# State-space steps: rotated inputs and scans in PSUM, two state buffers, outputs of two steps together

### What does this kernel compute?

```python
def ssm_mixer(u, a_re, a_im, log_dt, b_re, b_im, c_re, c_im, d_skip, w_glu):
    u32 = u.astype(f32).reshape(B, L, N_SSM_GROUPS, SSM_GROUP)     # 512 tokens, 64 groups of 16
    ...                                        # ab = exp(lam * dt), bb = (ab - 1) / lam * b
    bu_re = jnp.einsum('blgc,gnc->blgn', u32, bb_re)               # 64 states a group
    bu_im = jnp.einsum('blgc,gnc->blgn', u32, bb_im)
    _, _, s_re, s_im = lax.associative_scan(_scan_combine, (a_re_t, a_im_t, bu_re, bu_im), axis=1)
    y = (jnp.einsum('blgn,gcn->blgc', s_re, c_re) - jnp.einsum('blgn,gcn->blgc', s_im, c_im)
         + d_skip.reshape(N_SSM_GROUPS, SSM_GROUP) * u32)
    g = jax.nn.gelu(y)
    hg = g @ w_glu
    return hg[..., :SSM_WIDTH] * jax.nn.sigmoid(hg[..., SSM_WIDTH:])
```

### What does the change do?

The two multiplied inputs are added in place, in PSUM, instead of in `z_re` and `z_im`; the scans run in PSUM too, and so do two of the products of the rotation back. The states alternate between two buffers in SBUF. `outputs_pair` makes 128 rows of outputs of two steps at once, in four column groups, and stands at the end of every second step, ahead of the next inputs; inputs now wait for `state_done` of the step that used the PSUM buffer before. `bu_read` is gone. A row of chunk numbers moves over the rotary permutation, and for that the constants are placed differently and are 128 columns wider.

```diff
-        s_re, s_im = att[:, 5120:5632], att[:, 5632:6144]
+        s_buf = [(att[:, 5120:5632], att[:, 5632:6144]), (att[:, 7168:7680], att[:, 7680:8192])]
...
-        tmp_s, chunk_no = att[:, 7168:7680], att[:, 7680:7680 + CHUNKS]
+        chunk_no = cst[:, 452:452 + CHUNKS]
...
                 own.wait(m_im)
-                m_sum = own.mark(tt(zr, zr, u_im, ALU.add))
+                m_sum = own.mark(tt(u_im, zr, u_im, ALU.add))
                 own.wait(m_re)
-                tt(zi, zi, u_re, ALU.subtract).then_inc(bu_read, 1)
+                m_dif = own.mark(tt(u_re, zi, u_re, ALU.subtract))
                 if n + 1 < STEPS:
                     angles(n + 1)
                 own.wait(m_sum)
-                for z in (z_re, z_im):
-                    if z is z_im:
-                        dve.wait_ge(bu_read, n + 1)
-                    for h, v in enumerate(HALVES):
+                for z in (u_im, u_re):
+                    if z is u_re:
+                        own.wait(m_dif)
+                    for h in range(2):
                         mag = scol[:, 0, 2 * n + h:2 * n + h + 1].broadcast_to([P, CHUNKS])
-                        m_z = own.mark(dve.tensor_tensor_scan(z[:, v], mag, z[:, v], 0.0, ALU.mult, ALU.add))
-                    if z is z_re:
+                        m_z = own.mark(dve.tensor_tensor_scan(z[:, h], mag, z[:, h], 0.0, ALU.mult, ALU.add))
+                    if z is u_im:
                         m_zre = m_z
                 if n % 2 and n > 2:
                     gelu((n - 3) // 2)
-                if n:
-                    dve.wait_ge(ssm_y, 2 * n)
+                if n >= 2:
+                    dve.wait_ge(ssm_y, 4 * (n // 2))
+                sr, si_ = (v.rearrange("p (h j) -> p h j", h=2) for v in s_buf[n % 2])
                 own.wait(m_zre)
-                own.mark(tt(s_re, z_re, c, ALU.mult))
+                m_a = own.mark(tt(sr, u_im, cc, ALU.mult))
                 own.wait(m_z)
-                m_a = own.mark(tt(s_im, z_im, c, ALU.mult))
-                m_b = own.mark(tt(tmp_s, z_im, s, ALU.mult))
+                m_b = own.mark(tt(si_, u_re, cc, ALU.mult))
                 own.wait(m_a)
-                m_c = own.mark(tt(z_re, z_re, s, ALU.mult))
+                m_c = own.mark(tt(u_im, u_im, ss, ALU.mult))
                 own.wait(m_b)
-                own.mark(tt(s_re, s_re, tmp_s, ALU.subtract))
+                m_d = own.mark(tt(u_re, u_re, ss, ALU.mult))
                 own.wait(m_c)
-                own.link(tt(s_im, s_im, z_re, ALU.add))
+                own.mark(tt(si_, si_, u_im, ALU.add))
+                own.wait(m_d)
+                own.link(tt(sr, sr, u_re, ALU.subtract))
                 dve.nop().then_inc(state_done, 1)
...
                 if m >= 2:
-                    pe.wait_ge(bu_read, m - 1)
+                    pe.wait_ge(state_done, m - 1)
...
-            def outputs_step(m):
-
-                k = m // 2
-                pe.wait_ge(state_done, m + 1)
-                if m % 2 == 0 and k >= 2:
+            def outputs_pair(k):
+
+                pe.wait_ge(state_done, 2 * k + 2)
+                if k >= 2:
                     pe.wait_ge(gelu_done, k - 1)
                 x_k = tiles[:, 8 + k, :].rearrange("p (j e) -> p e j", e=2)
-                half = []
-                for h in range(2):
-                    q = 2 * (m % 2) + h
-                    ch = slice(32 * q, 32 * q + 32)
+                quarter = []
+                for q in range(4):
+                    ch, (re, im) = slice(32 * q, 32 * q + 32), s_buf[q // 2]
                     y = o_ps[ch, k % 2, :].rearrange("p (j e) -> p e j", e=2)
-                    half.append((ch, y, s_re[:, h * CHUNKS:(h + 1) * CHUNKS], s_im[:, h * CHUNKS:(h + 1) * CHUNKS]))
-                for ch, y, re, im in half:
+                    h = slice(q % 2 * CHUNKS, (q % 2 + 1) * CHUNKS)
+                    quarter.append((ch, y, re[:, h], im[:, h]))
+                for ch, y, re, im in quarter:
                     pe.matmul(y[:, 0], cb_st[ch, k], x_k[ch, 0], start=True, stop=False)
...
             for m in range(STEPS):
-                for n, u in enumerate(range(done, units_by(m))):
+                for u in range(done, units_by(m)):
                     one_pair(("sg" if u < 16 else "pg" if u < 32 else "pi", 0), u % 16 // 4, u % 4)
-                    if n == 0 and m + 1 < STEPS:
-                        inputs_step(m + 1)
                 done = units_by(m)
-                if m:
-                    outputs_step(m - 1)
-            pe.wait_ge(bu_read, STEPS - 1)
+                if m and m % 2 == 0:
+                    outputs_pair(m // 2 - 1)
+                if m + 1 < STEPS:
+                    inputs_step(m + 1)
+            pe.wait_ge(state_done, STEPS - 1)
             one_pair(("pi", 0), 1, 0, ps=s_ps)
             one_pair(("pi", 0), 1, 1, ps=s_ps)
-            outputs_step(STEPS - 1)
+            outputs_pair(STEPS // 2 - 1)
             one_pair(("pi", 0), 1, 2, ps=s_ps)
             one_pair(("pi", 0), 1, 3, ps=s_ps)
-            pe.wait_ge(bu_read, STEPS)
+            pe.wait_ge(state_done, STEPS)
```

More of the change, by code:

```diff
@@ L38 @@
 C_Q, C_KV, C_KR, C_G = 4352, 4864, 5376, 5440
-CONST = {"ident": 0, "perm": 128, "mask": 256, "block": 512, "invf": 514, "icnt": 515, "sign": 579, "end": 580}
+CONST = {"ident": 0, "mask": 128, "block": 384, "invf": 386, "icnt": 387, "sign": 451, "perm": 452, "end": 452 + 256}
 PARAM_LAYOUT = [("pre", 32), ("post", 32), ("sub", 2), ("qn", 8), ("kvn", 8), ("gain2", 16), ("pscale", 8),
@@ L94, in shape_constants @@
     for m in range(P):
-        c[m ^ 32, 128 + m] = 1.0
-        c[m, 579] = -1.0 if (m % 64) < 32 else 1.0
+        c[m ^ 32, 452 + m] = 1.0
+        c[m, 451] = -1.0 if (m % 64) < 32 else 1.0
     q, k = np.arange(P)[:, None], np.arange(P)[None, :]
[L98 to L102, removed]
+    c[:, 128:256] = np.where(k > q, 0.0, -1e30)
+    c[:, 256:384] = np.where(k <= q, 0.0, -1e30)
+    c[:64, 384] = 1.0
+    c[64:, 385] = 1.0
+    c[:, 386] = (np.float32(10000.0) ** (-(np.arange(0, 64, 2, dtype=np.float32)) / np.float32(64)))[np.arange(P) % 32]
     for g, w in enumerate(WINDOWS):
-        c[:, 515 + 16 * g:515 + 16 * g + 16] = w / np.minimum(np.arange(16) + 1, w)
+        c[:, 387 + 16 * g:387 + 16 * g + 16] = w / np.minimum(np.arange(16) + 1, w)
     return c
@@ L218, in build_program @@
         tiles_flat = tiles[:, :, :].rearrange("p k n -> p (k n)")
-        ident, perm = cst[:, 0:128], cst[:, 128:256]
-        band = cst[:, 256:512]
+        ident, perm = cst[:, 0:128], cst[:, 452:580]
+        band = cst[:, 128:384]
         pos_i, angle, turns = att[:, 8192:8704].bitcast(I32), att[:, 8192:8704], att[:, 8704:9216]
@@ L259, in build_program @@
         ca_st = tiles_flat[:, 2048:4096].rearrange("p (k r n) -> p k r n", k=8, r=2)
-        cb_st = cst[:, 256:512].rearrange("p (k n) -> p k n", k=8)
+        cb_st = cst[:, 128:384].rearrange("p (k n) -> p k n", k=8)
         gates_p = att[:, 4096:8192].rearrange("p (k n) -> p k n", k=8)
@@ L336, in build_program @@
         ssm_exp, ssm_e0 = sem("ssm_exp"), sem("ssm_e0")
-        turns_done, ang_done, trig_done, bu_done, bu_read = (sem(k) for k in (
-            "turns_done", "ang_done", "trig_done", "bu_done", "bu_read"))
+        turns_done, ang_done, trig_done, bu_done = (sem(k) for k in (
+            "turns_done", "ang_done", "trig_done", "bu_done"))
         state_done, ssm_y = sem("state_done"), sem("ssm_y")
@@ L1225, in _ @@
             dve.tensor_copy(ident_b[:], ident)
-            dve.tensor_copy(mask_b[:], cst[:, 384:512]).then_inc(ready, 1)
+            dve.tensor_copy(mask_b[:], cst[:, 256:384]).then_inc(ready, 1)
             def trig_tables():
@@ L1231, in trig_tables @@
                 own.link(dve.tensor_copy(turns, pos_i))
-                own.link(ts(angle, turns, cst[:, 514:515], None, ALU.mult))
+                own.link(ts(angle, turns, cst[:, 386:387], None, ALU.mult))
                 for i, t in enumerate((sin_t, cos_t)):
@@ L1239, in trig_tables @@
                     own.link(ts(t[:], t[:], i * TWO_PI / 4, PI_SAFE, ALU.add, ALU.min))
-                    ts(t[:], t[:], -PI_SAFE, None if i else cst[:, 579:580], ALU.max,
+                    ts(t[:], t[:], -PI_SAFE, None if i else cst[:, 451:452], ALU.max,
                        *(() if i else (ALU.mult,))).then_inc(trig_in, 1)
@@ L1497, in _ @@
                 for g in range(2):
-                    ins = ts(bd_g[:, r, :, g, :], bb[:, r], cst[:, 512 + g:513 + g], None, ALU.mult)
+                    ins = ts(bd_g[:, r, :, g, :], bb[:, r], cst[:, 384 + g:385 + g], None, ALU.mult)
             ins.then_inc(ssm_tp, 1)
@@ L1514, in _ @@
                         dst = c_st[:, 4 * i:4 * i + 4].rearrange("p t r (q g c) -> p t r q g c", q=4, g=2)[:, :, r, :, g, :]
-                        ins = ts(dst, src, cst[:, 512 + g:513 + g], 1.0 - 2.0 * r, ALU.mult, ALU.mult)
```

(7 more changed lines are left out.)

### What did one profiled run look like?

One profiled execution on the slowest core, in us unless ns is written; L12 is line 12 of the kernel. 1 busy time (PEld: TensorE's weight loads), 2 busy tenths in 40 slices (PEclk: granted clock), 3 DMA queues, 4 the chain that ended last, 5 costly groups with the idle time before them and its releaser, 6 DMA issues. The chain is left out here.

```text
span 2702.0 us, 34745 instructions
## 1 busy us (share of the span) xinstructions
PE 2618.2 (97%) x12578; PEld 2095.2 (78%) x12578; DVE 1436.1 (53%) x1962; ACT 939.0 (35%) x1898; POOL 1179.9 (44%) x860
## 2 busy tenths in 40 slices
PE   8999999999999899999999999899999999999997
PEld 6787887877787678788787778778777778788885
DVE  6453136458622735313745863285899996210534
ACT  5233224226422423322422642242455433322321
POOL 6552452442444445245244244434333456454542
PEclk9999999999999999999999999999999999999998
DMA  5342342241433334234234143343222323433321
GB/s 181 101 128 65 94 132 63 79 120 48 164 99 95 107 104 129 63 101 125 63 86 113 48 166 100 93 147 103 86 80 85 134 85 110 156 96 94 106 93 77
DMA packets 253114, 278.18 MB, mean 103 GB/s; under 512 B 22848, under 2 KB 239552, under 8 KB 250560
## 3 DMA queue, kind: packets, MB, share of 16 engines
q1 hardware_dynamic: 247424, 231.77, 29.1%
q10 hardware_dynamic: 5568, 44.74, 4.2%
HBM read 246.06 MB, written 20.97 MB: 99 GB/s over the span
## 5 line engine op out<-in xcount | busy, mean ns | idle before, releaser
L578 POOL TENSOR_TENSOR w_lo<-w_raw,w_hi 128x512 fp32r<-128x512 f32 x856 | 1179.7, 1402 | 1480.8 <-ACT w_hi L591 1480.3
L1827 PE MATMUL gemm_ps<-act_hi,w_hi 128*128 128x512 f32 x2720 | 1080.6, 397 | 48.0 <-DVE act_lo L1037 36.2
L1829 PE MATMUL gemm_ps<-act_hi,w_lo 128*128 128x512 f32 x2720 | 1063.0, 391 | 0.0
L1828 PE MATMUL gemm_ps<-act_lo,w_hi 128*128 128x512 f32 x2720 | 1062.8, 391 | 0.0
L591 ACT CAST w_hi<-w_raw 128x512 fp32r<-128x512 f32 x856 | 486.5, 618 | 1285.5 <-PE gemm_ps L1829 1086.5
L1827 PEld LDWEIGHTS gemm_ps<-act_hi,w_hi 128*128 128x128 f32 x2720 | 512.6, 188 | 184.6 <-issue 55.9
L1829 PEld LDWEIGHTS gemm_ps<-act_hi,w_lo 128*128 128x128 f32 x2720 | 512.6, 188 | 108.8
L1828 PEld LDWEIGHTS gemm_ps<-act_lo,w_hi 128*128 128x128 f32 x2720 | 512.9, 189 | 103.1 <-issue 1.4
L1029 DVE TENSOR_TENSOR tiles<-gemm_ps,rstd 128x512 f32<-128x512 f32 (+1 forms) x50 | 34.1, 690 | 272.0 <-PE gemm_ps L1829 267.8
L1440 DVE COPY tiles<-gemm_ps 128x512 f32 x28 | 19.4, 692 | 179.0 <-PE gemm_ps L1829 178.5
L1772 DVE TENSOR_TENSOR tiles<-gemm_ps,att 128x512 f32<-128x512 f32 x16 | 11.0, 690 | 141.6 <-PE gemm_ps L1829 141.6
(11 more groups left out here) (395 smaller groups left out, 3082.9 us busy)
## 6 DMA issues: line engine op xcount, KB each, us to landing
w_raw<-in_w_in_dram SPq DMA_DIRECT2D x248, 512.0 KB
w_raw<-in_w_out_dram SPq DMA_DIRECT2D x96, 512.0 KB
w_raw<-in_w_ple_gate_dram SPq DMA_DIRECT2D x32, 512.0 KB
att<-tiles SPq DMA_DIRECT2D x136, 64.0 KB, 2.0
gate_scratch<-att ACTq DMA_DIRECT2D x16, 512.0 KB, 2.7
x_scratch<-tiles ACTq DMA_DIRECT2D x4, 2048.0 KB, 7.5
att<-x_scratch ACTq DMA_DIRECT2D x2, 4096.0 KB, 13.2
w_raw<-in_w_glu_dram SPq DMA_DIRECT2D x32, 256.0 KB
```

The lines of the kernel that those rows point to most:

```text
L578: ins = pool.tensor_tensor(w_lo[:, s, k], w_raw[:, s, k], w_hi[:, s, k].bitcast(F32), ALU.subtract)
L1827: pe.matmul(ps, left_hi, right_hi, start=first, stop=False, skip_group_check=True)
L1828: pe.matmul(ps, left_hi, right_lo, start=False, stop=False, skip_group_check=True)
L1829: return pe.matmul(ps, left_lo, right_hi, start=False, stop=last, skip_group_check=True)
```

### How fast was the old version?

| | |
|---|---|
| median time | 2702.99 us |
| the profiled execution's own time | 2703.82 us |
| its span in the trace | 2702.0 us |
| granted TensorE clock, mean over the span | 0.992 |
| TensorE matmuls busy | 2618.2 us (97%) |
| VectorE busy | 1436.1 us (53%) |
| first and last scan of the state-space steps (L1590) start | 1902.8 us, 2138.6 us |

### Faster or slower?

The edit saved 0.81% of the run time.

| | before | after |
|---|---|---|
| median time | 2703.1 us (4 runs, 2701.55 to 2704.71) | 2680.84 us (4 runs, 2678.18 to 2683.71) |
| ratio to before | | 0.9919, 95% interval 0.9907 to 0.9931 |
| the profiled execution's own time, its span | 2703.82 us, 2702.0 us | 2678.18 us, 2676.4 us |
| matmuls busy, VectorE busy, over the span | 2618.2 us, 1436.1 us | 2589.6 us, 1407.2 us |

What follows compares the result with a forecast made beforehand. TensorE was taken to set the pace at 14.2 us a step, VectorE falling under 14. From 2703 us, less 20 for outputs and 2.5 for switches, plus 2 for waits: 2682 us, 2671 to 2692 in 8 of 10 cases.

Steps and rivals of the forecast that it cites:

- four column groups side by side cost what two did: TensorE's outputs: four groups share a 0.43 us wave, so 2.5 us saved for each of 8 pairs, 20 us.
- VectorE's relief: State-space steps: scans and first output products shrink with PSUM operands, 25 us, near 1.6 us a step; TensorE sets the pace.
- Fewer switches: TensorE, outputs directly ahead of inputs: one switch between product kinds fewer per pair, about 0.35 us each, 2 to 3 us.
- new waits: TensorE waiting for a whole state step: 2 us of new waits allowed near the end of the stage.
- has almost two steps of room: TensorE, before outputs: it waits for a whole state step but has almost two steps of room; 2 us of waits allowed.
- The rival that was named: VectorE's scans on PSUM take 1.76 us against 0.90, 54 us more less 20 saved: 2737 us; slower given 0.06.

### Why was the prediction right, and where not?

Forecast were 2682 us (2671 to 2692) from 2703; measured were 2680.84. The time fell because four column groups now share each wave of the outputs, and that was forecast rightly. One step of the reasoning failed, and that its term in the sum still fits is luck.

- **The main cause: four column groups side by side cost what two did.** Forecast was 20 us, from waves of equal length (a wave is the same product in all groups). Measured: a wave of four groups starts 0.43 us after the one before, as a wave of two did, and two steps' outputs take 2.45 us where one step's took 2.41. With a pair's outputs made in two halves of two groups, one after the other, and all else as changed, the kernel took 2700.8 us, 20.0 us more, which is the kernel before within the error (ratio 0.9994). The Trainium skill, "TensorEngine Tiling (Array Packing)" (section "Key Properties"), says that different tiles can load weights and multiply in parallel; the trace agrees, with 8 products instead of 4 in the same 0.43 us.
- **VectorE's relief: forecast about 25 us in the stretch, with the time set by TensorE.** The forecast lengths came out: the scans went from 902 to 674 ns, the first output product from 1456 and 1146 to 674 and 679, and VectorE was busy for 28.9 us less in the stretch. That it has no term of its own in the sum was right for the old order: in the kernel before, with GpSimd's subtractions cut from 256 to 8 columns, no scan took over 687 ns and the time fell by only 5.9 us. That TensorE sets the pace alone was not right, as the failed step shows.
- **Fewer switches less new waits, forecast as 2.5 us gained and 2 us lost.** Together with PSUM and the second buffer they come to 1.8 us between the kernel before and the one with only the four groups undone, and that is not clear of noise. In the traces the waits grew by 2.3 us, from 4.2 to 6.5, and 3.0 us of the stretch's 19.7 are left for the switches once outputs and waits are taken off. The 0.35 us that the forecast gave to a switch is idle time ahead of weight loads; TensorE's products show no gap there.
- **The step that failed: "has almost two steps of room", with new waits only near the end of the stage.** It has none. TensorE waits before seven of the eight pairs, 0.93 us on average, for the odd step's states, and not before the last pair. The 2 us forecast for waits fit the 2.3 us by luck. The forecast counted buffers and VectorE's busy time, but not ScalarE: as the waits read, a step cannot go on before its cosines, ScalarE makes them behind weight casts, and the casts wait for TensorE's products. There what VectorE loses in the odd step is waited for: with inputs and scans back in SBUF and all else as changed, VectorE lost 4.3 us in an odd step and TensorE waited 5.31 us instead of 1.02. The waits came to 37.8 us, the granted clock fell to 0.50 after seven of the eight, and the kernel took 2729.84 us, 49 more than the changed one and 27 more than the one before.
- So the relief on VectorE, forecast as something that merely lets TensorE set the pace, is what makes the new order affordable at all. With outputs by pairs and two state buffers, but inputs and scans in SBUF and two groups at a time, the kernel took 2746.29 us, 44 more than before; with inputs and scans in PSUM it took 2700.8 us, and only the four groups bring the time below that of before.
- The rival that was named (scans in PSUM as slow as the disturbed ones, 2737 us) did not come: no scan of the changed kernel took over 689 ns. Its sum also took TensorE's 20 us off a time that VectorE would have set.

Not settled is what moves the start of the odd step. ScalarE's place in the loop was read from the waits and not shown by a run; an earlier place for its angles was not tried. Nor was the new order without the second buffer.

### What carries over to other kernels?

Small products that leave column groups of TensorE empty may be gathered until four groups fill a wave; here a wave of four cost the 0.43 us of a wave of two. Such gathering delays the products until all their operands are there, so follow the loop of waits through every engine, not only the busy shares and the number of buffers. Scans that read one operand from PSUM took at most 689 ns in the changed kernel, with GpSimd's subtractions beside them, where those with both in SBUF took up to 1762 before. Taking GpSimd's work away was worth 5.9 us in the old order; moving inputs and scans to PSUM was worth 45 us in the new one with two groups and 49 with four.

### What did the runs show of the hardware?

A wait of about 1 us before each pair did not move TensorE's clock: granted 1.00 over the stretch of the changed kernel. After a wait of 5.31 us, with inputs and scans back in SBUF, it was lower: the clock was then granted at 0.50 (1.2 GHz instead of 2.4), the waves started 0.85 us apart instead of 0.43, and a pair of outputs took 4.57 us instead of 2.45. So this 4.3 us longer wait cost about 6.4 us; with other pairs taking from 3.72 us, not all cost so much. A scan of 256 columns ran as fast in PSUM (670 ns in the median) as in SBUF with GpSimd's work cut (668 ns).
